# The gated layer of an S5 mixer on one core: five of its eight output tiles as pairs by seven block products

## The diff under test

The first three tiles (`NT`) stay slabs. The other five (`NG`) become pairs: gate slab and value slab of one tile. The sums of y (T1 to T4, for the four pairs of input tiles k and k + 4) are made during the first three tiles: ACT copies two tiles of y into `gform` (`g_rows`), DVE makes four sums in it (`g_sums_of`), ACT and DVE split them (`g_form_hi`, `g_form_lo`). In a pair ACT copies three products out of PSUM (`g_keep`), DVE adds others to them (`g_add`), ACT takes tanh of the two halves of the gate (`g_tanh`), and DVE gates and adds to x for each half apart (`g_gated`). Loads are of both slabs of a tile into the room of a pair (`load_g`), and the first slabs of the MLP behind it are split as after another block of pairs.

```diff
+NT = 3
+NG = 8 - NT
...
@@ SP @@
+            def load_g(g):
+                if g == 1:
+                    sp.wait_ge(w_ready, split_no(I_GLU + 2 * NT - 1))
+                elif g:
+                    sp.wait_ge(w_ready, g_split(g - 2, 4))
+                for m in range(2):
+                    c = m * D + (NT + g) * P
+                    sp.dma_start(g_raw[g % 2][:, :, m * P:(m + 1) * P], slab_glu[:, :, c:c + P]).then_inc(blk_in[g % 2], 16)
...
@@ wait_x @@
+            if stage == 3 and q >= NT:
+                eng.wait_ge(glu_done, NT + 2 * (q - NT + 1))
...
@@ ACT @@
+            def g_keep(g, n):
+                act.wait_ge(slab_done, g_product(g, n))
+                if n == 2 and g:
+                    act.wait_ge(q_dve, g_read(g - 1, 4))
+                nc.scalar.activation(g_kept_in[n - 1], ps[:, 7 if n == 2 else 4 + g % 2, 0:HN], ACT.Copy).then_inc(q_act, 1)
+
+            def g_tanh(g, half):
+                n = 1 if half else 3
+                act.wait_ge(q_dve, g_read(g, n))
+                nc.scalar.activation(g_sig[half], g_kept_in[n - 1], ACT.Tanh, scale=0.5).then_inc(q_act, 1)
...
+            g_a11_hi(0)
+            gate_act_of(2)
+            prepared(0)
+            g_s12_hi(0)
+            prepared(1)
+            g_s34_hi(0)
+            g_a2_hi(0)
+            prepared(2)
+            for g in range(NG):
+                g_keep(g, 1)
+                if g:
+                    prepared(NT - 1 + g)
+                g_keep(g, 2)
+                if g + 1 < NG:
+                    g_a11_hi(g + 1)
+                g_keep(g, 3)
+                g_tanh(g, 1)
+                if g + 1 < NG:
+                    g_s12_hi(g + 1)
...
+                g_tanh(g, 0)
+                if g + 1 < NG:
+                    g_s34_hi(g + 1)
+                    g_a2_hi(g + 1)
...
@@ DVE @@
+            def g_sums_of(k):
+                f = gform
+                dve.wait_ge(q_act, g_row(k, 1))
+                own.link(V.tensor_tensor(f[:, 1], f[:, 1], f[:, 0], ALU.subtract))
+                own.link(V.tensor_tensor(f[:, 0], f[:, 2], f[:, 0], ALU.subtract))
...
+            def g_add(g, n):
+                bank, product = ((6, 4), (4 + g % 2, 5), (7, 6))[n - 1]
+                dve.wait_ge(slab_done, g_product(g, product))
+                dve.wait_ge(q_act, g_kept(g, n))
+                V.tensor_tensor(g_kept_in[n - 1], g_kept_in[n - 1], ps[:, bank, 0:HN], ALU.add).then_inc(q_dve, 1)
+
+            def g_gated(g, half):
+                xh = x[:, NT + g, half * HN:(half + 1) * HN]
+                dve.wait_ge(q_act, g_kept(g, 4 if half else 5))
+                if half:
+                    dve.wait_ge(slab_done, g_product(g, 7))
+                dve.wait_ge(q_dve, g_read(g, 3 + half))
+                value = ps[:, 4 + g % 2, 0:HN] if half else g_kept_in[1]
+                V.scalar_tensor_tensor(g_sig[half], g_sig[half], 1.0, value, ALU.add, ALU.mult).then_inc(q_dve, 1)
+                dve.wait_ge(q_dve, g_read(g, 4 + half))
+                V.scalar_tensor_tensor(xh, g_sig[half], -0.5, xh, ALU.mult, ALU.add).then_inc(glu_done, 1)
...
+            for g in range(NG):
+                if g:
+                    g_gated(g - 1, 0)
+                    g_gated(g - 1, 1)
+                g_s34_lo(g)
+                g_a2_lo(g)
+                prep_lo(dve, g, 2, V_FFN1)
+                if g + 1 < NG:
+                    g_sums(g + 1)
+                    g_a11_lo(g + 1)
+                else:
+                    prep_lo(dve, NG, 2, V_FFN1)
+                    prep_lo(dve, NG + 1, 2, V_FFN1)
+                g_add(g, 1)
+                g_add(g, 2)
+                if g + 1 < NG:
+                    g_s12_lo(g + 1)
+                else:
+                    up_lo(UP[2])
+                g_add(g, 3)
...
@@ PE @@
-            with pe.Fori(0, 7) as j:
-                for q in range(2):
-                    product(pe, I_GLU + 2 + q, j, hid)
+            for q in range(2 * NT - 2):
+                product(pe, I_GLU + 2 + q, 0, hid)
             pe.wait_ge(ssend_rows, 1)
...
+                pe.wait_ge(w_ready, g_split(g, 1))
+                if g >= 2:
+                    pe.wait_ge(q_dve, g_read(g - 2, 5))
+                g_quad(X, a11, B11, True)
+                pe.wait_ge(w_ready, g_split(g, 2))
+                pe.wait_ge(q_dve, g_read(g - 1, 3) if g else g_form(3, 2))
+                g_quad(Z, s1, T1, True)
+                pe.wait_ge(q_act, g_kept(g, 1))
+                g_quad(X, s2, T2, False, True)
+                pe.wait_ge(w_ready, g_split(g, 4))
+                g_quad(Y, a12, B21, True)
+                pe.wait_ge(q_act, g_kept(g, 3))
+                g_quad(X, s3, T3, False, True)
+                g_quad(Z, s4, B22, False, True)
+                pe.wait_ge(q_dve, g_read(g, 2))
+                g_quad(X, a22, T4, False, True)
```

More of the change, by code:

```diff
@@ L56, with pairs_before @@
 PLAIN = (I_FFN[0] + 16, I_FFN[0] + 32)
-BEHIND = (UP[1], PLAIN[0], UP[3], UP[4], UP[5])
+BEHIND = (UP[1], PLAIN[0], UP[2], UP[3], UP[4], UP[5])
 def blocks_before(slab):
     return sum(slab >= s for s in BEHIND)
+def pairs_before(slab):
+    return NQ * (slab >= I_OUT) + sum(NG if s == UP[2] else PAIRS_F for s in BEHIND if slab >= s)
 def behind(slab):
@@ new lines, in g_a11_hi, with g_s12_hi @@
+            def g_a11_hi(g):
+                act.wait_ge(blk_in[g % 2], g_loads(g))
+                if g:
+                    act.wait_ge(slab_done, g_product(g - 1, 1))
+                nc.scalar.activation(wx_hi[:, 0], g_quads(g)[0], ACT.Copy).then_inc(whi_done, 1)
+            def g_s12_hi(g):
+                act.wait_ge(pair_sums, g_sum(g, 3))
+                act.wait_ge(slab_done, g_product(g - 1, 3) if g else product_no(I_GLU + 2 * NT - 2))
+                nc.scalar.activation(two(whi[:, 1]), wsum[:, 0:2], ACT.Copy).then_inc(whi_done, 1)
@@ L1477, in _ @@
+            prepared(KT - 1)
             for b in range(2, 6):
@@ L2648, in _, with g_views, g_quad, pair_g @@
             product(pe, I_GLU + 1, 0, hid, y_of, range(5, KT))
-            with pe.Fori(0, 7) as j:
-                for q in range(2):
-                    product(pe, I_GLU + 2 + q, j, hid)
+            for q in range(2 * NT - 2):
+                product(pe, I_GLU + 2 + q, 0, hid)
             pe.wait_ge(ssend_rows, 1)
+            def g_views(t, k):
+                if t > 2:
+                    slot = (1, 2, 0, 3)[t - 3]
+                    return gT_hi[k][:, slot], gT_lo[k][:, slot]
+                kk, half = ((k, 1), (4 + k, 0), (4 + k, 1))[t]
+                c = slice(half * HN, (half + 1) * HN)
+                return hid_hi[:, kk, c], hid_lo[:, kk, c]
+            def g_quad(out, w, t, first=False, add=False):
+                for k in range(4):
+                    hi, lo = g_views(t, k)
+                    for n, (wi, a) in enumerate(((0, hi), (0, lo), (1, hi))):
+                        last = nc.tensor.matmul(out, w[wi][:, k, :], a, start=(first and k == 0 and n == 0),
+                                                stop=(k == 3 and n == 2), skip_group_check=add)
+                last.then_inc(slab_done, 1)
+            def pair_g(g):
+                a11, s3, s4 = ((wx_hi[:, i], wx_lo[:, i]) for i in range(3))
+                s1, s2, a22, a12 = ((whi[:, i, c:c + 4], wlo[:, i, c:c + 4]) for i, c in ((1, 0), (1, 4), (0, 0), (0, 4)))
+                B11, B22, B21, T1, T2, T3, T4 = range(7)
+                X, Y, Z = (ps[:, b, 0:HN] for b in (4 + g % 2, 6, 7))
+                pe.wait_ge(w_ready, g_split(g, 1))
[14 more added lines that the diff above has]
+                g_quad(X, a22, T4, False, True)
+            for g in range(NG):
+                pair_g(g)
             for b in range(2, 6):
```

210 lines of the change are left out of this document (167 added, 43 removed).

## The computation

```python
def s5_mixer(x, ...):                                   # layer 1 of 2
    ...                                                 # states, then y of shape (B, L, 1024)
    y = jax.nn.gelu(y.reshape(B, L, D_MODEL))
    ag = jnp.einsum('bld,de->ble', y, w_glu)            # w_glu: 1024 x 2048
    a, g = jnp.split(ag, 2, axis=-1)
    out = a * jax.nn.sigmoid(g)
...
x = x + out                                             # then the MLP of the layer:
x = x + sq_relu_mlp(rms_norm(x, g), w_up, w_down)
```

## The kernel as it stood

| | |
|---|---|
| median of 3 runs | 1287.1 us (1286.09 to 1287.59) |
| the profiled execution, its own time | 1288.25 us |
| its span, first to last instruction | 1286.5 us |
| busy in the span | PE 98%, PEld 95%, DVE 69%, ACT 42%, POOL 27% |
| mean granted TensorE clock | 0.998 of full speed |
| gated layer | about 777 to 883 us of the span |

### Profiler output for the unedited kernel

One profiled execution on the slowest core, in us unless ns is written; L12 is line 12 of the kernel. 1 busy time (PEld: TensorE's weight loads), 2 busy tenths in 40 slices (PEclk: granted clock), 3 DMA queues, 4 the chain that ended last, 5 costly groups with the idle time before them and its releaser, 6 DMA issues.

```text
span 1286.5 us, 24611 instructions
## 1 busy us (share of the span) xinstructions
PE 1257.9 (98%) x10060; PEld 1223.2 (95%) x10060; DVE 892.3 (69%) x1320; ACT 537.5 (42%) x834; POOL 345.5 (27%) x353
## 2 busy tenths in 40 slices
PE   8999999999999999999999999999999999999997
PEld 7999997799999999999999888999999999999997
DVE  4778857867786686754775696334885785785785
ACT  6434465432552552431442244223643543543553
POOL 1000036525000001999998661121000000000011
PEclk9999999999999999999999999999999999999999
DMA  7233224223223222332225995223223223223212
GB/s 190 67 99 98 67 77 104 76 66 115 66 96 101 65 98 67 81 107 82 82 76 132 185 158 149 83 83 112 82 70 111 82 70 111 82 71 111 82 66 74
DMA packets 208737, 122.07 MB, mean 95 GB/s; under 512 B 34704, under 2 KB 204360, under 8 KB 208656
## 3 DMA queue, kind: packets, MB, share of 16 engines
q1 hardware_dynamic: 205680, 119.70, 34.4%
q10 hardware_dynamic: 2976, 1.25, 0.7%
HBM read 110.18 MB, written 10.75 MB: 94 GB/s over the span
## 4 chain that ended last, share of the span: by engine, by line
PE 86%; DVE 6%; ACT 3%; issue 2%; DMA 1%; POOL 1%; SPq 0%; ACTq 0%; DVEq 0%; POOLq 0%
PE ps L457 54%; PE ps L2489 20%; PE ps L2256 5%; DVE wlo L441 1%; PE ps L2603 1%; DVE x L1974 1%; DMA U<-d_y 1%; PE ps L2372 1%; PE ps L2574 1%; PE ps L2459 1%; DVE Htok L1858 1%; PE ps L2591 1%; DMA xtok<-in_x_sample 0%; PE ps L2580 0%; ACT qkvo L1215 0%
## 5 line engine op out<-in xcount | busy, mean ns | idle before, releaser
L457 PE MATMUL ps<-xg_hi,whi 128*128 128x288 f32 x1232 | 264.1, 295 | 2.4 <-DVE wlo L441 1.9
L457 PE MATMUL ps<-xg_hi,wlo 128*128 128x288 f32 x1232 | 263.3, 295 | 0.0
L457 PE MATMUL ps<-xg_lo,whi 128*128 128x288 f32 x1232 | 261.4, 293 | 0.0
L457 PEld LDWEIGHTS ps<-xg_hi,whi 128*128 128x128 f32 x1232 | 196.8, 188 | 4.4 <-issue 2.0
L457 PEld LDWEIGHTS ps<-xg_lo,whi 128*128 128x128 f32 x1232 | 196.7, 187 | 0.0
L457 PEld LDWEIGHTS ps<-xg_hi,wlo 128*128 128x128 f32 x1232 | 196.2, 187 | 0.0
L441 DVE TENSOR_TENSOR wlo<-raw,whi 128x1024 fp32r<-128x1024 f32 x71 | 115.1, 1623 | 55.2 <-ACT whi L436 54.9
L436 ACT ACTIVATE whi<-raw 128x1024 fp32r<-128x1024 f32 x71 | 74.9, 1057 | 177.3 <-PE ps L457 170.7
L457 PE MATMUL ps<-hid_hi,whi 128*128 128x288 f32 x640 | 137.4, 296 | 2.7 <-DVE hid_lo L2118 2.0
L457 PE MATMUL ps<-hid_hi,wlo 128*128 128x288 f32 x640 | 136.8, 294 | 0.0
L457 PE MATMUL ps<-hid_lo,whi 128*128 128x288 f32 x640 | 136.1, 294 | 0.0
(11 more groups left out here) (493 smaller groups left out, 2554.2 us busy)
## 6 DMA issues: line engine op xcount, KB each, us to landing
raw<-in_ffn_w_up SPq DMA_DIRECT2D x64, 512.0 KB, 4.0
raw<-in_ffn_w_down SPq DMA_DIRECT2D x24, 1024.0 KB, 5.0
raw<-in_ffn_w_down SPq DMA_DIRECT2D x16, 512.0 KB, 3.7
raw<-in_s_w_glu SPq DMA_DIRECT2D x16, 512.0 KB, 3.9
raw<-in_mlstm_w_in SPq DMA_DIRECT2D x13, 512.0 KB, 3.8
raw<-in_mlstm_w_out SPq DMA_DIRECT2D x8, 512.0 KB, 4.1
qraw<-in_mlstm_w_in SPq DMA_DIRECT2D x3, 1024.0 KB, 5.4
raw<-in_mlstm_w_in SPq DMA_DIRECT2D x3, 1024.0 KB, 5.3
```

What stands on the lines that cost most here:

```text
L457: last = nc.tensor.matmul(ps[:, 2 * s + c, 0:HN], w[:, s, k, :], a[:, k, c * HN:(c + 1) * HN], start=(k == 0 and n == 0), stop=(k == KT - ...
```

## Expected

PE, busy for 98% of the span, was taken as the bound; -7.9 (matmuls) + 4.4 (entry) + 10.9 (pairs) - 0.2 (behind) = +7.2 us on 1288.25, thus 1295.4, or 1294.3 against the median. Forecast's own range 1290.5 to 1298; overall 1284.5 to 1298.5.

## Timing with the edit

New time over old: 1.0052, so slower.

The changed kernel takes 1293.51 us (median of 6 runs, 1292.86 to 1295.57), the kernel before 1287.16 beside it (6 runs, 1286.09 to 1287.86): ratio 1.0052, 95% interval 1.0041 to 1.0063, so it is slower by 6.35 us. The profiled execution took 1294.25 us, 6.0 more than that of before, with a span of 1292.4 us.

A forecast was written before the change was run, and what follows sets the result against it.

The forecast's parts named there:

- 60 matmuls less: PE in the gated layer: five tiles at 96 matmuls become five pairs at 84, 7.9 us less.
- round without POOL: DVE's work per pair, by instructions and two trips to ACT alone: 12.0 us against PE's 11.12.
- POOL's price in a round: POOL's two instructions beside DVE's splits and `prep_lo`: 2.3 us less about 0.2, making the round 14.1.
- third, fourth, seventh product in a full round: PE's waits in a pair, for `g_keep` 0.6, low part of a12, a22 1.3, addition 2 1.1: together 3.0 us.
- entry and pairs together: PE's waits: 4.4 us at the entry, 10.9 in the pairs (three full rounds 9.0, last pair 1.9).
- behind the pairs: The tile is ready for the MLP a little earlier: 0.2 us given back of PE's 0.73 idle.
- POOL does not stand in the way: Rival: squares fall into DVE's waits or POOL yields; round 11.9, -4.6, 1282.5 us; chance 0.20.
- Half of it: Rival: half of POOL's price; a round of 12.8, an entry of 3, +0.5, 1287.6 us; chance 0.12.
- worse: Rival: idle PE gets a lower clock, or `wlo`, `wsum`, `g_gated` all meet POOL: +11 and more, 1298.5; chance 0.06.

The follow-up runs named there:

- experiment 1: Changed kernel with POOL squaring and adding only one column of tiles 3 to 6 (those sums of squares left out): 1285.53 us, ratio 0.9989.
- experiment 3: Changed kernel with all of POOL's work kept but later: squares wait for a11's low part, the sum for that of s1, s2: 1286.0 us, ratio 0.9990.
- experiment 2: Changed kernel with ACT making the next pair's high part of s1, s2 before the first tanh: 1288.18 us, ratio 1.0013.
- experiment 9: Changed kernel with the split of a12, a22 before that of s3, s4 on ACT and DVE: 1294.26 us, ratio 1.0054.
- Experiment 4: Changed kernel with only one of the four groups of sums of y made and used for all four: 1290.53 us, ratio 1.0028.
- experiment 8: experiment 7 with the entry rearranged: pair 0's first copy and a11's low part earlier, POOL's work on tile 1 held back: 1281.2 us, ratio 0.9955.
- experiment 7: experiment 2 with the squares of tiles 2 to 6 on ACT and POOL's sum at experiment 3's place: 1282.33 us, ratio 0.9962.
- experiment 6: experiment 3 and experiment 2 together on the changed kernel, the whole computation: 1283.35 us, ratio 0.9975.
- experiment 10: experiment 8 with experiment 9's turn, a12, a22 split before s3, s4: 1280.66 us, ratio 0.9948.
- Experiment 5: experiment 1 and experiment 2 together on the changed kernel, the same squares left out: 1282.16 us, ratio 0.9964.

## Review

### Why the prediction was right

| step | predicted | measured |
|---|---|---|
| 60 matmuls less | -7.9 | 60 less; with -7.9 the sum closes to 0.6 in eight of the ten experiments |
| round without POOL | 12.0 | 11.87 (experiment 1) |
| POOL's price in a round | 2.1 | 2.11 (13.98 - 11.87) |
| third, fourth, seventh product in a full round | 0.6, 1.3, 1.1 | 0.55, 1.26, 0.97 |
| entry and pairs together | 4.4 + 10.9 = 15.3 | 4.1 + 10.1 = 14.2 by the view of waits, 15.0 by distances |
| behind the pairs | -0.2 | -0.6 |
| sum | +7.2 | +6.0 profiled, +6.35 in the medians |

The forecast stood on two groups of rows. The earlier trace rows showed that PE's pace for a pair is 11.12, and gave the distances out of which DVE's round could be added up. The earlier trace rows gave the price of POOL beside DVE, at another place of the same kernel; experiment 1 measures it without the rest, experiment 3 shows that it is one of position. The Trainium skill ("SBUF — State Buffer", section "SBUF: two separate sides") speaks of a whole instruction: of GpSimd's that reads SBUF and VectorE's with two inputs there, whichever starts first has the shared pair of ports until it ends. With POOL's undisturbed 1.15 and 1.44 (experiment 3) that would be an estimate of 2.59 in a round; the rows say 2.11. My reading, not tested apart, is that what starts during the other's instruction has waited for a part of it anyway. That an operation with an input in PSUM goes free is shown by experiment 3's additions.

The sum is 1.2 too long against the profiled +6.0. Read as distances, the waits are 0.3 shorter than forecast (rounds of 13.98 for 14.1), and behind the pairs, where PE had 0.73 idle and I gave back 0.2, the change wins 0.4 more. The last 0.5 is not traced to one cause: ahead of the pairs the two profiled executions differ by more than that. The layer's first weight load comes 0.9 later in the change (777.89 for 777.00), PE waits 0.6 less there for y (2.2 for 2.8), and the kernel before had a stretch at the granted clock 0.50 from 741.9 to 745.3 us.

Of the rivals, "POOL does not stand in the way" had the right round (11.9) but, at 1282.5, a time 3 us short of experiment 1's 1285.53: it left out most of the entry, where experiment 1 still waits 4.1 us. "Half of it" is what experiment 2 made, by the other half: 1288.18 at a round of 12.80, for which it gave 12.8 and 1287.6. That the time agrees so well is partly luck: the rival's entry of 3 did not come, the entry kept its waits. The lower clock of "worse" did not come in the change (1.00 in all the windows above); it came in experiment 9, below. One sentence of the forecast was wrong. Of the entry it says: "If any of this runs better, what it gives comes back as waits in the rounds". Experiment 4 gained 2.7 at the entry with the rounds as they were: an earlier start of DVE's chain is kept, since the chain itself, not PE, sets the end. What does come back is a wait of PE that is taken away without making DVE's chain shorter (experiment 9, all of it; experiment 8, most of it, within the entry).

### What to carry to other kernels

When matmuls are traded for work on another engine, add up that engine's whole round from one pair to the next, with its trips to other engines, and compare it with the matmuls' pace: the place where TensorE is seen to wait only shows the round, and mending that place (experiment 9) moves the wait. Then look what VectorE does when GpSimd's instructions start: two waits that put them beside operations on PSUM and beside VectorE's own waits gave back 7.2 us, more than the change lost. And an engine with idle time can be a better place for such side work than one whose instructions hold up the bound: with the squares on ACT (experiment 7) the round was 11.27, with POOL's held back (experiment 6) 11.78.

### What the runs showed that was not expected

An instruction of POOL on one column lasted until the DVE instruction that it met had ended (experiment 1, 1.04 us): its duration in the profile is waiting, and tells little of its work.

The granted clock fell behind two of four waits. In experiment 9 PE waited four times for the seventh product. Windows of this kernel, before, directly behind and after the second of these waits:

```profile
838.00:848.90 10.90, 8.63 (x64) 8.17 (x62) 10.68 (x14) 4.48 (x9) 4.29 (x2) 1.00 0.36 98
848.90:850.30 1.40, 1.32 (x9) 1.32 (x10) 0.31 (x2) 1.08 (x2) 0.00 (x0) 0.97 0.00 0
850.30:853.60 3.30, 3.30 (x16) 3.30 (x15) 2.72 (x6) 1.96 (x3) 0.00 (x0) 0.50 0.00 0
853.60:862.00 8.40, 8.28 (x63) 8.05 (x61) 8.37 (x9) 2.80 (x6) 4.29 (x2) 1.00 0.45 120
```

Its timeline of weight loads has the waits ahead of that stretch and ahead of the third:

```profile
848.98 0.30 PEld L2928 LDWEIGHTS ps<-hB_lo,whi 128*128 128x128 f32 x2 [2.26 <-DVE sbuf L2337]
...
862.97 0.30 PEld L2928 LDWEIGHTS ps<-hB_lo,whi 128*128 128x128 f32 x2 [1.32 <-DVE sbuf L2337]
```

Behind the waits of 2.26 and 2.27 (at 877) the granted clock was 0.50 for 3.4 us, the lower of the two levels (1.2 GHz), and weight loads came 0.24 us apart instead of 0.13; behind those of 1.50 (at 835) and 1.32 it stayed 1.00. The length of the wait alone does not tell when this happens. Near 745 us, ahead of the layer, PE stood for 1.95 us in experiments 4, 6, 8 and 10 alike; the clock stayed 1.00 in 4 and 8 and was 0.50 for 6.8 us in 6 and 10. In the kernel before it fell to 0.50 at 741.9 behind a wait of 1.18. What decides stays open here.

In the table experiment 9 has the largest gap between "by waits" and the time: two stretches of 3.4 us at 0.24 for 0.13 are some 3 us of work that took PE's waiting time (an estimate from these distances), and 11.7 + 3 is about the change's 14.8. DVE's rows show no delay by it, since PE's work had room in DVE's round; where PE bounds, such a stretch would cost some 1.5 us on top of the wait (half of these 3). The other three executions of experiment 9, at a mean granted clock of 0.998 and 0.999 for this one's 0.995, took 1293.64 to 1294.57, so without these stretches nothing was won either. Experiment 5's gap of 1.0 stays unexplained. PE's wait of 0.4 for POOL's sum at the norm (L529), which "by waits" leaves out, is there in the change and in experiments 4 and 9 alone; counted, it brings the gap of 5 to 0.6, but that of 7 from 0.6 to 1.0, the other way.
